# Sharing feed-forward weights between the first two blocks, converting late weights in mid-run and splitting the transposed probabilities over two engines

**Profile.** One profiled execution on the slowest core, in us unless ns is written; L12 is line 12 of the kernel. 1 busy time (PEld: TensorE's weight loads), 2 busy tenths in 40 slices (PEclk: granted clock), 3 DMA queues, 4 the chain that ended last, 5 costly groups with the idle time before them and its releaser, 6 DMA issues.

```text
span 2822.1 us, 45367 instructions; the slowest of 8 cores (2800.6 to 2822.1 us)
## 1 busy us (share of the span) xinstructions
PE 2354.3 (83%) x13976; PEld 1169.4 (41%) x13976; DVE 1211.7 (43%) x2452; ACT 919.6 (33%) x2194; POOL 391.7 (14%) x815
## 2 busy tenths in 40 slices
PE   3999697898899989989889876777688689797996
PEld 1445343344444444444445432334243344344453
DVE  2334143454463464463454333433543543654442
ACT  1122121343343353453354367423031122123210
POOL 1010110110110111014344111211000000000100
PEclk9999899899999999999999998898789899898998
DMA  7989987544554434438668683477758633643432
GB/s 148 171 155 209 222 236 172 185 146 140 178 162 141 163 133 157 164 105 206 150 140 176 183 243 125 141 195 172 213 128 189 229 127 130 215 165 105 172 120 90
DMA packets 108821, 465.64 MB, mean 165 GB/s; under 512 B 21456, under 2 KB 34384, under 8 KB 73136
## 3 DMA queue, kind: packets, MB, share of 16 engines
q1 hardware_dynamic: 68192, 317.60, 33.0%
q0 software_dynamic: 40400, 145.15, 27.1%
HBM read 470.30 MB, written 102.31 MB: 203 GB/s over the span
## 4 chain that ended last, share of the span: by engine, by line
PE 55%; DMA 19%; issue 7%; ACT 7%; DVE 7%; SPq 3%; POOL 1%; DVEq 0%; ACTq 0%; POOLq 0%
PE ps L1311 22%; PE ps L1331 15%; DMA arena<-w_gu 5%; DMA wscr<-arena 4%; PE ps L1347 3%; ACT arena L1609 2%; PE ps L2472 2%; DMA o_kv<-arena 2%; DVE arena L1653 2%; PE ps L2429 2%; DMA arena<-wscr 2%; PE ps L1297 1%; DMA arena<-w_d 1%; PE ps L1445 1%; DVE arena L1770 1%
## 5 line engine op out<-in xcount | busy, mean ns | idle before, releaser
L1311 PE MATMUL ps<-arena 128*128 128x512 bf16 x4224 | 981.8, 390 | 85.1 <-DMA arena<-w_gu 51.2
L1311 PEld LDWEIGHTS ps<-arena 128*128 128x128 bf16 x4224 | 414.7, 100 | 578.9 <-issue 144.6
L1331 PE MATMUL ps<-arena 128*128 128x512 bf16 x2200 | 497.4, 386 | 13.5 <-DMA arena<-w_d 13.3
L1669 DVE SCALAR_TENSOR_TENSOR arena<-arena,ps 128x512 f32<-128x512 f32 x264 | 181.2, 686 | 495.0 <-ACT arena L1522 495.0
L1522 ACT ACTIVATE arena<-ps 128x512 f32<-128x512 f32 x264 | 158.2, 600 | 554.8 <-PE ps L1311 544.3
L1331 PEld LDWEIGHTS ps<-arena 128*128 128x128 bf16 x2200 | 215.4, 99 | 272.1 <-issue 32.9
L1653 DVE SCALAR_TENSOR_TENSOR arena<-arena 128x1024 bf16<-128x1024 f32 (+1 forms) x136 | 173.6, 1280 | 220.0 <-POOL arena L1854 219.7
L1609 ACT ACTIVATE arena<-ps,arena 128x256 bf16<-128x256 f32 x384 | 176.5, 474 | 218.7 <-DVE arena L1770 218.5
L1675 DVE TENSOR_TENSOR arena<-ps,arena 128x512 bf16<-128x512 f32 x264 | 182.2, 690 | 72.2 <-PE ps L1311 63.1
L1509 ACT ACTIVATE arena<-arena 128x1024 bf16<-128x1024 f32 x136 | 143.3, 1055 | 170.5 <-DVE arena L2666 57.1
L1852 POOL TENSOR_SCALAR arena<-arena 128x1 f32<-128x1 f32 x136 | 26.1, 192 | 1068.4 <-ACT arena L1509 1061.0
(11 more groups left out here) (216 smaller groups left out, 2331.3 us busy)
## 6 DMA issues: line engine op xcount, KB each, us to landing
arena<-wscr SPq DMA_DIRECT2D x171, 1024.0 KB, 5.8
wscr<-arena SPq DMA_DIRECT2D x42, 1024.0 KB, 11.8
arena<-w_gu POOLq DMA_DIRECT2D x33, 1024.0 KB, 14.3
arena<-hs SPq DMA_DIRECT2D x30, 512.0 KB, 13.5
arena<-wscr SPq DMA_DIRECT2D x18, 768.0 KB, 5.1
arena<-w_d POOLq DMA_DIRECT2D x12, 1024.0 KB, 12.7
arena<-xo SPq DMA_DIRECT2D x17, 512.0 KB, 13.1
hs<-arena POOLq DMA_DIRECT2D x17, 512.0 KB, 7.7
```

The source lines that it names most:

```text
L1311: ins = e.matmul(self.ps[f.i][:, 0:512], lhsT=wv[:, w, k, col], rhs=self.uT1[:, k, 0:512], start=(k == 0), stop=(k == 7))
L1331: ins = e.matmul(self.ps[f.i][:, :], lhsT=self.hT[:, s.f0 + k, x * 128:(x + 1) * 128], rhs=wv[:, k, :], start=(s.part == 0 and k == 0), st ...
L1669: e.scalar_tensor_tensor(out=t[:, 0:512], in0=t[:, 0:512], scalar=1.0, in1=self.ps[g.i][:, :], op0=ALU.add, op1=ALU.mult).then_inc(self.fr ...
```

**Timings so far.**

- Time before, median of 3 runs: 2816.47 us (2809.36 to 2901.8)
- Profiled execution, its own time: 2823.59 us
- Its span, slowest core: 2822.1 us (cores 2800.6 to 2822.1)
- TensorE (PE) busy: 2354.3 us, 83%
- VectorE (DVE) / ScalarE (ACT) / GpSimd (POOL) busy: 1211.7 / 919.6 / 391.7 us
- Mean granted TensorE clock, eight cores: 0.937 to 0.944 of full speed
- Moved by DMA: 465.64 MB, mean 165 GB/s

**Reference program.**

```python
def swiglu_half(x, norm_g, w_gate, w_up, w_down):
    u = rmsnorm(x, norm_g)
    return x + 0.5 * ((jax.nn.silu(u @ w_gate) * (u @ w_up)) @ w_down)
...
def band_attn(q, k, v, steps):
    n, s, kv, g, dh = q.shape
    pad = (-s) % BLOCK
    if pad:
        q = jnp.pad(q, ((0, 0), (0, pad), (0, 0), (0, 0), (0, 0)))
        k = jnp.pad(k, ((0, 0), (0, pad), (0, 0), (0, 0)))
        v = jnp.pad(v, ((0, 0), (0, pad), (0, 0), (0, 0)))
    nb = (s + pad) // BLOCK
    qb = q.reshape(n, nb, BLOCK, kv, g, dh)

    def with_prev(x):
        xb = x.reshape(n, nb, BLOCK, kv, dh)
        prev = jnp.concatenate([jnp.zeros_like(xb[:, :1]), xb[:, :-1]], axis=1)
        return jnp.concatenate([prev, xb], axis=2)

    kk, vv = with_prev(k), with_prev(v)
    sc = jnp.einsum('nbqkgd,nbjkd->nbkgqj', qb, kk, preferred_element_type=jnp.float32) * ATTN_SCALE
    qi = jnp.arange(BLOCK)[:, None]
    kj = jnp.arange(2 * BLOCK)[None, :]
    dist = qi + BLOCK - kj
    band = (dist >= 0) & (dist <= steps)
    has_prev = (jnp.arange(nb) > 0)[:, None, None] | (kj >= BLOCK)[None]
    mask = band[None] & has_prev
    sc = jnp.where(mask[None, :, None, None], sc, -jnp.inf)
    lse = jax.nn.logsumexp(sc, axis=-1)
    p = jnp.exp(sc - lse[..., None]).astype(v.dtype)
    o = jnp.einsum('nbkgqj,nbjkd->nbqkgd', p, vv, preferred_element_type=jnp.float32)
    o = o.reshape(n, nb * BLOCK, kv, g, dh)[:, :s]
    lse = jnp.transpose(lse, (0, 1, 4, 2, 3)).reshape(n, nb * BLOCK, kv, g)[:, :s]
    return o, lse
...
def cross_attn(h, mem_k, mem_v, norm_g, w_q, w_o):
    n, s, _ = h.shape
    q = (rmsnorm(h, norm_g) @ w_q).reshape(n, s, MEM_HEADS, MEM_HEAD_DIM)
    sc = jnp.einsum('nshd,nmhd->nhsm', q, mem_k, preferred_element_type=jnp.float32) * MEM_SCALE
    p = jax.nn.softmax(sc, axis=-1).astype(mem_v.dtype)
    o = jnp.einsum('nhsm,nmhd->nshd', p, mem_v, preferred_element_type=jnp.float32)
    return o.astype(h.dtype).reshape(n, s, MEM_WIDTH) @ w_o
...
def decoder_layer(x, pos, attn_a, attn_b, mem_k, mem_v, ffn1, mix, cross, ffn2):
    n, s, _ = x.shape
    h = swiglu_half(x, *ffn1)
    mix_norm, w_in, sink, w_branch_a, w_branch_b, w_out = mix
    q_a, k_a, v_a, q_b, k_b, v_b, g_a, g_b = project_mixers(h, pos, mix_norm, w_in)
    o_a, lse_a = attn_a(q_a, k_a, v_a)
    o_a = o_a * jax.nn.sigmoid(lse_a - sink.astype(jnp.float32).reshape(N_KV_A, GROUP_A))[..., None]
    outs, lses = [], []
    for g, (window, dilation) in enumerate(DIL_GROUPS):
        o, lse = attn_b(q_b[:, :, g, :, None], k_b, v_b, dilation, window // dilation)
        outs.append(o)
        lses.append(lse)
    wts = jax.nn.softmax(jnp.stack(lses), axis=0)
    o_b = jnp.sum(wts[..., None] * jnp.stack(outs), axis=0)
    branch_a = o_a.astype(h.dtype).reshape(n, s, Q_A_W) @ w_branch_a
    branch_b = o_b.astype(h.dtype).reshape(n, s, KV_B_W) @ w_branch_b
    h = h + (jax.nn.sigmoid(g_a) * branch_a + jax.nn.sigmoid(g_b) * branch_b) @ w_out
    h = h + cross_attn(h, mem_k, mem_v, *cross)
    h = swiglu_half(h, *ffn2)
    return h, k_a, v_a, k_b, v_b
```

**Patch.** Blocks 0 and 1 now run as one pair (`plan_two`): each `gu1` weight job is loaded once and used by block 0 and, two steps later, by block 1, whose activations go to a second buffer (`hT2`) in space that attention uses later. The `d1` jobs of block 0 are stored, and block 1 reloads them from the scratch. The projections of the memory move from block 1 into block 2. The thirty weight jobs that only phase 3 uses (gates, branches, output, cross attention, second feed-forward) are converted from f32 to the bf16 scratch by DMAs from HBM to HBM during blocks 2 to 6, six in each, and phase 3 reloads them as bf16. The transposed probabilities of a unit go to two PSUM banks, four 128 x 128 parts in each; ScalarE copies one half and VectorE the other, for every kind of prompt unit. The steps of a norm are set further apart in the list (squares, scaling, transpose), so that other work lies between them, and the first weight load is issued ahead of the masks.

```diff
-        j.uses = 0
-        j.passing = name in ("gu1", "d1") and (name, g) not in self.passed
-        j.first = j.passing or (name, g) not in self.scr
-        if j.passing:
-            self.passed.add((name, g))
-            j.origin = j
-        else:
-            if j.first:
-                self.scr[(name, g)] = j
-            j.origin = self.scr[(name, g)]
+        j.uses, j.lag = 0, 0
+        if (name, g) in self.pre:
+            self.scr[(name, g)] = self.pre[(name, g)]
+        j.first = (name, g) not in self.scr
+        if j.first:
+            self.scr[(name, g)] = j
+        j.origin = self.scr[(name, g)]
         j.origin.uses += 1
...
+        self.hT2 = c(22528).rearrange("p (f t) -> p f t", f=NF)
+        self.at = self.o_Q
...
+            b.fjob[f // 2] = b.lead.fjob[f // 2] if b.lead else self.pl.job(wname, f // 2, 4096)
+        s.job = b.fjob[f // 2]
+        s.job.lag = 1 if b.lends or b.lead else 0
...
+        if s.jj == 1 and not b.lends:
             s.job.done = (self.full[s.last.i], s.last.k)
...
-        u.T = self.pl.take()
+        u.T, u.T2 = self.pl.take(), self.pl.take()
         u.PT_old = self.seq[u.n - 2].V if u.n >= 2 else None
-        u.tev = "act" if u.n % 2 and u.kind != "16" else "dve"
...
+        self.late = [(n, g) for n in ("gate", "br", "out", "mq", "mo", "gu2", "d2") for g in range(WSHAPES[n][0])]
...
+    def plan_pw(self, b, name, g):
+
+        s = self.step("pw")
+        s.name, s.g, s.after, s.k, s.uses = name, g, b.gu[-1].u, b.i - 2, 0
+        s.n = KCS[g % 3] * 512 if name == "d2" else WSHAPES[name][1]
+        s.i = "c%s%d" % (name, g)
+        s.pre = True
+        self.npw[s.k] += 1
+        self.pl.pre[(name, g)] = s
...
+    def plan_two(self, h, o, nxt):
+
+        h.lends, o.lead, h.hT, h.uTf = True, h, self.hT2, self.uTm
+        self.plan_load(h)
+        self.step("const").early = True
+        self.plan_load(o)
+        self.step("const").early = False
+        nh, no = self.norm1(h), self.norm1(o)
+        for x in range(5):
+            if x < 4:
+                self.plan_na(nh[x])
+            if x:
+                self.plan_nb(nh[x - 1])
+                self.plan_nc(nh[x - 1])
+        for f in range(NF + 2):
+            if f < NF:
+                self.plan_gu(h, f, "gu1")
+            if 1 <= f <= 3:
+                for n in no[2 * f - 2:2 * f]:
+                    self.plan_na(n)
+                    self.plan_nb(n)
+            if f == 3:
+                for n in no:
+                    self.plan_nc(n)
+            if f % 2 and f > 2:
+                self.plan_gu(o, f - 3, "gu1")
+                self.plan_gu(o, f - 2, "gu1")
+        for half in range(2):
+            for part in range(3):
+                self.plan_dn(h, half, part, "d1")
+        nm = self.normm(h)
+        for k in range(6):
+            self.plan_dn(o, k // 3, k % 3, "d1")
+            ns = nm[2 * k:2 * k + 2] if k < 2 else []
+            if k == 2:
+                for n in nm:
+                    self.plan_nc(n)
+                self.free_x(h)
+                self.plan_load(nxt)
+                f = h.tiles[-1].down[1]
+                self.plan_gain(4, GMEMKV, [(self.full[f.i], f.k)])
+                self.norm1(nxt)
+            if k in (3, 4):
+                ns = nxt.n1[2 * k - 6:2 * k - 4]
+            for n in ns:
+                self.plan_na(n)
+            for n in ns:
+                self.plan_nb(n)
+        for n in nxt.n1:
             self.plan_nc(n)
-        self.plan_gain(1, GMIX, [(self.s_u, self.memn[1].i + 1)])
+        self.plan_qkv(h)
+        self.plan_v4(h, 1)
...
-        self.plan_load(bl[0])
-        for n in self.norm1(bl[0]):
-            self.plan_na(n)
-            self.plan_nb(n)
-            self.plan_nc(n)
-        self.plan_memory()
+        self.plan_two(bl[0], bl[1], bl[2])
...
+                if f == 11:
+                    self.free_x(prev)
+                    if i == 2:
+                        self.plan_memory()
+                if i == 2:
+                    self.plan_memory_norm(f - 10)
...
+                if 2 <= b.i < 7 and f in (2, 6, 10, 14, 18, 21) and self.late:
+                    self.plan_pw(b, *self.late.pop(0))
...
-        u, f = s.u, s.u.T
+        u = s.u
         P = self.P[u.n % 3]
         self.read(e, u.S[0])
         self.read(e, u.S[1])
-        e.wait_ge(self.free[f.i], f.before)
-        for k in range(8):
-            ins = e.transpose(out=self.psb(f)[:, k * 128:(k + 1) * 128], in_=P[:, k * 128:(k + 1) * 128], identity=self.identb)
-        ins.then_inc(self.full[f.i], 1)
+        for f, ks in ((u.T, (0, 1, 2, 3)), (u.T2, (4, 5, 6, 7))):
+            self.empty(e, f)
+            for k in ks:
+                ins = e.transpose(out=self.psb(f)[:, (k % 4) * 128:(k % 4 + 1) * 128], in_=P[:, k * 128:(k + 1) * 128], identity=self.identb)
+            ins.then_inc(self.full[f.i], 1)
...
-        if u.tev == "act":
-            if u.PT_old:
-                self.filled(e, u.PT_old)
-            e.wait_ge(self.full[f.i], f.k)
-            e.activation(out=self.PT[u.n % 2], in_=self.psb(f), func=AF.Copy).then_inc(self.free[f.i], 1)
+        if u.PT_old:
+            self.filled(e, u.PT_old)
+        e.wait_ge(self.full[f.i], f.k)
+        e.activation(out=self.PT[u.n % 2][:, 0:512], in_=self.psb(f)[:, 0:512], func=AF.Copy).then_inc(self.free[f.i], 1)
...
-        if u.tev == "dve":
-            if u.PT_old:
-                self.filled(e, u.PT_old)
-            e.wait_ge(self.full[f.i], f.k)
-            e.tensor_copy(out=self.PT[u.n % 2], in_=self.psb(f)).then_inc(self.free[f.i], 1)
+        u, f = s.u, s.u.T2
+        if u.PT_old:
+            self.filled(e, u.PT_old)
+        e.wait_ge(self.full[f.i], f.k)
+        e.tensor_copy(out=self.PT[u.n % 2][:, 512:1024], in_=self.psb(f)[:, 0:512]).then_inc(self.free[f.i], 1)
...
+        self.pool_ahead(e, self.pl.jobs[0])
...
+                if j.origin.i in self.pl.casts:
+                    e.wait_ge(self.s_pw[j.origin.k], 16 * self.npw[j.origin.k])
+                else:
+                    e.wait_ge(self.s_ws[j.origin.slot], j.origin.store)
...
+    def pool_pw(self, e, s):
+        self.filled(e, s.after)
+        e.dma_start(out=self.wscr[s.i][:, :], in_=self.w[s.name][s.g, :, 0:s.n]).then_inc(self.s_pw[s.k], 16)
```

More of the change, by code:

```diff
@@ L282, in memory3 @@
         self.MV0 = c(2048).rearrange("p (x f) -> p x f", x=2)
+        self.gain.append(c(4096, F32))
         assert self.at <= self.o_Q + 16384
@@ L313, in semaphores @@
         self.s_c = [sem("const_loaded%d" % i) for i in range(5)]
-        self.s_gain = [sem("gain_loaded%d" % i) for i in range(4)]
+        self.s_gain = [sem("gain_loaded%d" % i) for i in range(5)]
         self.s_const = sem("const_made")
@@ L352, in semaphores @@
         self.s_sst = sem("sample_stored")
+        self.s_pw = [sem("late_weights_cast%d" % i) for i in range(5)]
         self.s_sgs = [sem("gate_stored%d" % i) for i in range(4)]
@@ L606, in plan @@
         self.pl.close_jobs()
+        self.pl.casts = {s.i for s in self.pl.pre.values()}
     def norm1(self, b):
-        b.n1 = [self.new_norm(t, GFFN1, self.uT1, 128 * x, [(self.s_x[t.slot], 16 * t.nload)]) for x, t in enumerate(b.tiles)]
+        b.n1 = [self.new_norm(t, GFFN1, b.uTf, 128 * x, [(self.s_x[t.slot], 16 * t.nload)]) for x, t in enumerate(b.tiles)]
         return b.n1
@@ L656, in plan_memory, with plan_memory_norm @@
             n = self.new_norm(t, GMEMKV, self.MU, 128 * x, [(self.s_x[t.slot], 16 * t.nload)])
-            self.plan_na(n)
-            self.plan_nb(n)
-            self.xfree.append((t.slot, [(self.s_u, n.i + 1)]))
-            self.memn.append(n)
-        for n in self.memn:
+            self.memn.append(n)
+    def plan_memory_norm(self, f):
+        if f in (4, 6):
+            self.plan_na(self.memn[f // 2 - 2])
+        if f in (5, 7):
+            n = self.memn[f // 2 - 2]
+            self.plan_nb(n)
+            self.xfree.append((n.t.slot, [(self.s_u, n.i + 1)]))
+        if f in (6, 8):
+            self.plan_nc(self.memn[f // 2 - 3])
@@ new lines, in free_x @@
+    def free_x(self, b):
+        for t, n in zip(b.tiles, b.nm):
+            self.xfree.append((t.slot, [(self.s_u, n.i + 1)] + ([t.saved] if t.saved else [])))
+    def plan_two(self, h, o, nxt):
[46 more added lines that the diff above has]
+        for n in nxt.n1:
@@ L675, in plan1 @@
         bl = self.blocks
-        self.plan_load(bl[0])
-        for n in self.norm1(bl[0]):
-            self.plan_na(n)
-            self.plan_nb(n)
-            self.plan_nc(n)
-        self.plan_memory()
+        self.plan_two(bl[0], bl[1], bl[2])
         for i, b in enumerate(bl):
-            prev = bl[i - 1] if i else None
+            if i < 2:
+                continue
+            prev = bl[i - 1]
             nxt = bl[i + 1] if i + 1 < len(bl) else None
             small = []
[L686 to L691, removed]
+            if prev.own:
+                for t in prev.tiles:
```

(62 more changed lines are left out.)

41 lines of the change are left out of this document (19 added, 22 removed).

**Forecast.** TensorE was taken to bound most of the span, except where it waits for converted f32 weights at the start and in the second phase. Gains of 35 + 57 + 20 - 5 = 107 us gave about 2710 us; expected 2705, between 2645 and 2775.

**After the run.** Change in run time: +1.2%.

The changed kernel is 1.2% slower: the ratio of its time to the time before is 1.012, with a 95% interval of 1.0068 to 1.0172 (2847.7 and 2847.9 us, against 2809.4 and 2816.5 us).

The account below looks back on a forecast made before the run.

Parts of the forecast that it names:

- 5 us: Mid-run, blocks 2 to 6: the thirty conversions compete with reloads; 5 us taken off the gain.
- 20 us of clock: Phase 3: shorter pauses of TensorE lift the clock, which stood at 0.82 in one stretch; a gain of 20 us.
- 57 us for waits that vanish: Phase 3: f32 weight waits of 32.3 us (gate, up) and 9.9 us (down) disappear, plus half of 30.5 us for reloads.
- the forecast of 77 us: Phase 3: 57 us for waits for weights and reloads, plus 20 us for the clock.
- near 345 us: Start: with weight jobs shared by blocks 0 and 1, block 2 starts near 345 us instead of 388.8 us.
- the forecast was 35: Start: gain of 35 us from the earlier block 2, counted after the memory projections come back inside block 2.
- counted as nothing: Attention units: values wait 36.6 us for VectorE's copy, but fuller ScalarE now gets half of every copy; no gain counted.
- The way in which it could end slower: Conversions hold up reloads and stores of blocks 2 to 6, ScalarE stretches attention units: 2880 us; chance of slower 0.04.
- within 2%: Whole kernel: time within 2% of before, chance 0.17, against 0.79 for faster by over 2% and 0.04 for slower.

**Why the prediction was wrong.**

**The main cause.** The kernel got slower because the thirty conversions of late weights from HBM to HBM, placed in blocks 2 to 6, held up the loads that TensorE waits for in those blocks. They cost 108 to 124 us up to block 7 and gave back 55 to 71 us from there to the end, in three pairs of kernels that differ in them alone (on the kernel before, on the changed one, and on the changed one with whole copies). Without them the changed kernel took 0.990 of the time before instead of 1.012; added alone to the kernel before they made it 1.017. The prediction had let the conversions compete with the reloads and put that at 5 us. That is the step that failed.

**Why 5 us was so wrong.** The prediction left it without a row of its own. On the mean the DMA engines are half empty in the middle of the kernel: from block 2 to block 7 their busy share was 0.53 before, 0.56 in the changed kernel without conversions and split copies, and 0.69 with the conversions put back. But the reloads of weights have a date: there are three slots for weight jobs, and a block uses up a job of 1 MB in 7.35 us. In block 2's gate and up run, where the memory's loads, stores of activations and conversions come together, the two main queues took 98% of the engines' time, and a reload landed after 25.4 us in the changed kernel and after 7.3 us in the same kernel without the conversions. Blocks 3 to 6 lost 16 to 24 us each (with whole copies), though the median reload there landed after 6.7 to 7.4 us: TensorE waited for a few late loads. With whole copies, its waits for the main loads from block 2 to block 7 (reloads, projection weights, caches) were 88 us with conversions and 13 us without, 75 of the 112 us lost there. Most of it goes with the bytes: thirty conversions of full size whose result nothing reads put the start of block 7 at 1484 us, as in the changed kernel, and thirty of an eighth of the columns, with the same steps on GpSimd, at 1384, against 1360 with none. The Trainium skill, "DMA: Bandwidth & Descriptors", section "Queues, rings and completion order", says that each DMA engine goes round robin over the queues that have work for it. The trace agrees as far as it goes: the reloads, in another queue than the conversions, are not served ahead of them (25.4 us beside them, 7.3 us without); that the queues take turns, no run here shows.

**The clock paid too, and was paid back.** With the conversions alone added to the kernel before, the mean granted clock from block 2 to block 7 fell from 0.97 to 0.92, between its levels of 1.2 and 2.4 GHz; TensorE stood idle for 207 us there instead of 106, and its busy time for the same matmuls rose by 15 us (901.93 to 917.37). Behind block 7 its busy time fell by 15 us (1151 to 1136). The prediction had counted 20 us of clock as a gain in phase 3 and nothing as a loss in phase 1.

**The gain in phase 3: right, and a little large.** Forecast were 57 us for waits that vanish and 20 for the clock. Before and after, the waits for weights ahead of gate, up and down fell from 73 to 22 us. With the conversions alone added to the kernel before, the stretch from block 7 to the end got 71 us shorter, 56 of them idle time of TensorE and 15 busy time; in the other two pairs it got 59 and 55 us shorter. But the forecast of 77 us was only half of an account: the work that moved had its price where it went.

**The start: right in kind.** With shared loads block 2 was forecast to start near 345 us and started at 332 us instead of 388. In the kernel with neither conversions nor split copies 28 us of this were left at block 3 (560 instead of 588), as the projections of the memory moved into block 2; the forecast was 35. That kernel, in which the shared loads and the norms set further apart stay, was 2.0% faster than before (0.9802, 0.9767 to 0.9836), about 55 us. In its profile 28 of 64 us are gained only behind block 7, where the shared loads no longer act. The prediction counted nothing there; the norms are the part of the change that reaches so far, but they were not tried alone.

**The split copies: counted as nothing, cost about 30 us.** Taking them back gained 0.013 of the time with conversions and 0.0095 without, 36 and 27 us. Up to block 7 they cost nothing without conversions (1360 us both ways) and 12 us with them (1484 against 1472). Without conversions they cost 23 us behind block 7, and the waits there account for 22 of them: the values of the units of dilation 16 waited 34.4 us for ScalarE's half, and 22.0 us for VectorE's whole copy; those of cross attention waited 29.0 us instead of 19.2. The wait in dilation 16 looks unchanged from before to after (36.6 and 35.7 us) only because the rest of the change had shortened it and the split took that back. The prediction saw that ScalarE was the fuller engine in that stage (86.06 against 59.49 us of 141) and still set gain against loss.

**The sum.** The shared loads and the norms gave about 55 us, the conversions took 49 to 63 us in the balance, and the split copies 27 to 36 us. Taken back one after the other, first the split and then the conversions, the ratios are 1.012, 0.9991 and 0.9802, which is the 1.2%, some 34 us, that was measured. The forecast had the conversions at plus 72 (77 in phase 3, less 5); its terms add up to about 2710 us, and the 2705 us that it then expects is a slip of no weight. The way in which it could end slower was named, conversions that hold up the reloads and a ScalarE that stretches the units, and both parts of it took place. At 1.2% the outcome is one that the forecast calls within 2%, with 17 chances in 100, but the time, 2848 us, lies well above its range, which ends at 2775.

**What to carry to other kernels.**

A transfer moved off the critical path is not free where it goes: read there what the transfers with a date need (here 1 MB every 7.35 us) and how long they take in the fullest stretch (7.3 us without the conversions, 25.4 with them), and not the mean share of the DMA engines. When several changes go in together, price each one in the stage where it acts: here a gain of 2.0% was hidden under two losses. A copy that is split over two engines is done when its later half is: here a half of 606 ns on ScalarE kept TensorE waiting longer than a whole of 680 ns on VectorE.

**What the runs showed of the hardware that was not expected.**

- A conversion from HBM to HBM is dear on the DMA engines: with thirty of them the software queue's share from block 2 to block 7 was 36.9% of 1136 us, without them 21.2% of 1024 us. The difference is 202 us of all 16 engines for 27.4 MB written, 7.4 us per MB (a conversion reads two MB of f32 for each). The hardware queue, with the reloads, took 3.0 us per MB in the stretch without conversions (118.35 MB in 34.6% of 1024 us) and as much with them (118.38 MB in 31.6% of 1136 us).
- Half of a copy out of PSUM costs more than half of its time: over the whole span, by the median, ScalarE took 606 ns for 128 x 512 bf16 in the changed kernel and 1032 ns for 128 x 1024 in the kernel with neither conversions nor split copies, VectorE 417 and 681 ns.
- More packets did not mean more delay: thirty conversions of an eighth of the columns had the software queue at 20634 packets and block 7 at 1384 us, thirty of full size at 17868 packets and 1484 us.
